# Entry and exit of a feed-forward block reordered in a one-core fp32 transformer layer

## What was changed

Products are listed in a new order: product 5 of block 0 and product 1 of block 1 come ahead of product 6 of block 0, product 5 of block 1 ahead of product 4 of block 0, and the sum of squares' matmuls behind product 3 of block 0. The low part of X1 gets a home of its own (`X1_lo`, in the memory of `vtok`), and is made beside units 0 to 3; the loads of `p_prompt` and `p_sample`, which go to that memory, move behind the last block's product 5. The weight parts of block 0 are made beside units 1 to 4 instead of 3 to 6, and those of block 1 partly beside unit 6. The order of ScalarE's and VectorE's lists for blocks 0 and 1 is written out; `c12` loses its scaling by the norm's root to `gate_scale`; block 0's product 4 is copied to `mid` by ScalarE. At the exit the first down slab is split beside the last block, the second and third each earlier among the parts of `mid`. The core of the diff:

```diff
--- before.py
+++ after.py
@@ -190,9 +190,10 @@
 
 def products():
 
-    out = [(1, 0)]
-    for c in range(FC):
-        out += [(5, c), (6, c), (2, c), (7, c)] + [(1, c + 1)] * (c + 1 < FC) + [(4, c), (3, c)]
+    out = [(1, 0), (5, 0), (1, 1), (6, 0), (2, 0), (7, 0), (5, 1), (4, 0), (3, 0)]
+    for c in range(1, FC):
+        out += [] if c == 1 else [(5, c)]
+        out += [(6, c), (2, c), (7, c)] + [(1, c + 1)] * (c + 1 < FC) + [(4, c), (3, c)]
     return {x: n + 1 for n, x in enumerate(out)}, out
...
-        shapes = [("uT", [P, KC, TT]), ("zT", [P, 14, TT]), ("ring", [P, RING + HI_RING, SLAB]), ("arena", [P, AR])]
+        shapes = [("uT", [P, KC, TT]), ("zT", [P, 14, TT]), ("ring", [P, RING + HI_RING, SLAB]), ("arena", [P, AR]),
+                  ("vtok", [P, 5, 2, P])]
...
+        X1_lo = vtok_r[:, 0:4 * HT].rearrange("p (a b) -> p a b", b=HT)
...
+            if part == "A11" and c == 1:
+                return ar_r(27136, 1, HALF)[:, 0, :]
             return a11_lo if part == "A11" and c >= 2 else w_half(c, part, w_set_lo)
 
...
-            eng.wait_ge(S["kv_out"], 16 * 12)
-            eng.dma_start(ptok[:, 0:4, :], a["p_prompt"].rearrange("l b (t p) d -> p (l b t) d", p=P)).then_inc(S["p_in"], 16)
-            eng.dma_start(ptok[0:NS, 4, :], a["p_sample"].rearrange("l b t d -> (l b t) d")).then_inc(S["p_in"], 16)
...
             eng.wait_ge(*product_done(2, FC - 2))
             load_slab(FIRST_DOWN)
+            eng.wait_ge(*product_done(5, FC - 1))
+            eng.dma_start(ptok[:, 0:4, :], a["p_prompt"].rearrange("l b (t p) d -> p (l b t) d", p=P)).then_inc(S["p_in"], 16)
+            eng.dma_start(ptok[0:NS, 4, :], a["p_sample"].rearrange("l b t d -> (l b t) d")).then_inc(S["p_in"], 16)
             eng.wait_ge(*product_done(2, FC - 1))
             load_slab(FIRST_DOWN + 1)
             eng.wait_ge(*product_done(4, FC - 1))
...
+                if (n, k) == (1, KC - 1):
+                    eng.wait_ge(*past("t_split", 10))
...
@@ -1320,27 +1327,55 @@
                     eng.wait_ge(*past("t_new", k + 1))
                     eng.activation(u_hi[:, k, HT:TT], X1[:, k, :], ACT.Copy).then_inc(S["t_high"], 1)
                 else:
-                    eng.wait_ge(*past("t_new", 3 * k - 6))
+                    eng.wait_ge(*past("t_new", 3 * k - 7))
                     eng.activation(X2_hi[:, k - 4, :], X2[:, k - 4, :], ACT.Copy).then_inc(S["t_high"], 1)
+                for part in {1: ("A11",), 2: ("S1", "S2", "A12"), 3: ("S3", "A22", "S4")}.get(k, ()):
+                    half_high(0, part)
+                if k == 6:
+                    for part in ("A11", "S1", "S2"):
+                        half_high(1, part)
                 if k < KC - HI_RING:
                     high_after(("wo", k))
                 square(1, k)
-                for part in {3: ("A11", "S1"), 4: ("S2", "A12"), 5: ("S3", "A22"), 6: ("S4",)}.get(k, ()):
-                    half_high(0, part)
-                if k == 6:
-                    half_high(1, "A11")
             keep(0, 0, 1, bank_a[0])
             eng.wait_ge(*done(("wo", KC - 1)))
-            eng.wait_ge(*past("t_new", 14))
+            eng.wait_ge(*past("t_new", 15))
             eng.activation(X3_hi, X3, ACT.Copy).then_inc(S["t_high"], 1)
             eng.wait_ge(*past("t_new", 16))
             eng.activation(X4_hi, X4, ACT.Copy).then_inc(S["t_high"], 1)
-            for c in range(FC):
+            half_high(1, "A12")
+            half_high(1, "S3")
+            keep(0, 1, 6, bank_a[0])
+            half_high(1, "A22")
+            half_high(1, "S4")
+            keep(0, 2, 7, bank_a[0])
+            keep(1, 0, 1, bank_a[1])
+            half_high(2, "A11")
+            half_high(2, "S1")
+            eng.wait_ge(*product_done(4, 0))
+            eng.activation(mid[:, 0, 0:HT], bank(bank_a[0])[:, 0:HT], ACT.Copy).then_inc(S["first_kept"], 1)
+            half_high(2, "S2")
+            half_high(2, "A12")
+            for h in range(2):
+                eng.wait_ge(*past("norm_sum", 1))
+                ins = eng.activation(rt[:, h * HT:(h + 1) * HT], bank(norm_banks[h])[:, 0:HT], ACT.Sqrt, bias=eps_t[:, :], scale=1.0 / D)
+            ins.then_inc(S["root_done"], 1)
+            keep(1, 1, 6, bank_a[1])
+            half_high(2, "S3")
+            keep(1, 2, 7, bank_a[1])
+            half_high(2, "A22")
+            half_high(2, "S4")
+            keep(2, 0, 1, bank_a[0])
+            silu(0)
+            first = split_index[step_slab("wo", KC - 1)] + 1
+            for c in range(2, FC):
                 s, more = c % 2, c + 1 < FC
-                if c and more:
+                if more:
                     half_high(c + 1, "A11")
-                if c:
-                    silu(c - 1)
+                silu(c - 1)
+                if not more:
+                    eng.wait_ge(*product_done(3, FC - 2))
+                    weights_high(first)
                 keep(c, 1, 6, bank_a[s])
                 if more:
                     for part in ("S1", "S2", "A12", "S3"):
@@ -1354,23 +1389,17 @@
                     half_high(c + 1, "S4")
                     keep(c + 1, 0, 1, bank_a[1 - s])
                 else:
-                    for m in range(4, 12):
+                    for m in range(4, 8):
                         mid_part(m)
-                if c == 0:
-                    for h in range(2):
-                        eng.wait_ge(*past("norm_sum", 1))
-                        ins = eng.activation(rt[:, h * HT:(h + 1) * HT], bank(norm_banks[h])[:, 0:HT], ACT.Sqrt, bias=eps_t[:, :], scale=1.0 / D)
-                    ins.then_inc(S["root_done"], 1)
-            first = split_index[step_slab("wo", KC - 1)] + 1
-            eng.wait_ge(*product_done(3, FC - 2))
-            weights_high(first)
+                    weights_high(first + 1)
+                    for m in range(8, 12):
+                        mid_part(m)
             silu(FC - 1)
             for m in range(12, 16):
                 mid_part(m)
-            weights_high(first + 1)
+            weights_high(first + 2)
             for m in range(16, FC):
                 mid_part(m)
-            weights_high(first + 2)
...
@@ -1913,23 +1942,25 @@
                     tt(X1[:, k, :], uT[:, k, n2], uT[:, k, n1], ALU.subtract).then_inc(S["t_new"], 1)
                     return
                 j, made = k - 4, 4 + 3 * (k - 4)
+                tt(X2[:, j, :], uT[:, k, n2], X1[:, j, :], ALU.subtract).then_inc(S["t_new"], 1)
                 tt(X3[:, j, :], uT[:, k, n2], uT[:, j, n2], ALU.subtract).then_inc(S["t_new"], 1)
-                tt(X2[:, j, :], uT[:, k, n2], X1[:, j, :], ALU.subtract).then_inc(S["t_new"], 1)
-                eng.wait_ge(*past("t_new", made + 2))
-                eng.wait_ge(*past("t_high", j + 1))
-                tt(uT_r[:, j, n2], X1[:, j, :], f32(u_hi[:, j, n2]), ALU.subtract).then_inc(S["t_split"], 1)
-                eng.wait_ge(*past("t_split", max(1, 2 * j)))
+                eng.wait_ge(*past("t_new", made + 1))
+                eng.wait_ge(*past("t_split", j + 1))
                 tt(X4[:, j, :], uT[:, k, n1], X2[:, j, :], ALU.subtract).then_inc(S["t_new"], 1)
 
             def t_low(k):
 
-                cols = slice(0, HT) if k < 4 else slice(0, TT)
                 eng.wait_ge(S["u_high"], KC + k + 1)
-                eng.wait_ge(*past("t_new", k + 1 if k < 4 else 3 * k - 5))
-                tt(uT_r[:, k, cols], uT[:, k, cols], f32(u_hi[:, k, cols]), ALU.subtract).then_inc(S["normed"], 1)
-                if k >= 4:
+                if k < 4:
+                    eng.wait_ge(*past("t_new", k + 1))
+                    tt(uT_r[:, k, 0:HT], uT[:, k, 0:HT], f32(u_hi[:, k, 0:HT]), ALU.subtract).then_inc(S["normed"], 1)
                     eng.wait_ge(*past("t_high", k + 1))
-                    tt(X2_lo[:, k - 4, :], X2[:, k - 4, :], f32(X2_hi[:, k - 4, :]), ALU.subtract).then_inc(S["t_split"], 1)
+                    tt(X1_lo[:, k, :], X1[:, k, :], f32(u_hi[:, k, HT:TT]), ALU.subtract).then_inc(S["t_split"], 1)
+                    return
+                eng.wait_ge(*past("t_high", k + 1))
...
 
                 eng.wait_ge(*past("half_high", half_count(c, part)))
                 if part == "A11":
-                    if c < 2:
-                        eng.wait_ge(*past("weights_summed", 4 * c + 3))
+                    if c == 0:
+                        eng.wait_ge(*past("weights_summed", 3))
                     elif c >= 3:
                         eng.wait_ge(*product_done(1, c - 1))
-                    else:
+                    elif c == 2:
                         eng.wait_ge(*past("norm_sum", 1))
                 else:
-                    eng.wait_ge(*past("weights_summed", 4 * c + (4 if part in ("S2", "A12", "S4") else 3)))
+                    eng.wait_ge(*past("weights_summed", 4 * c + {"S1": 2, "S3": 3, "A22": 3}.get(part, 4)))
```

(108 more changed lines are left out.)

## The computation

```python
def layer_back(h, outs, ng, so, mg, p_l, lw):
...
    h = h + (mg[:, :, 0] * a + mg[:, :, 1] * s) @ lw['w_o']
    f = rmsnorm(h, lw['ffn_norm'])
    h = h + (jax.nn.silu(f @ lw['w_ffn_gate']) * (f @ lw['w_ffn_up'])) @ lw['w_ffn_down']
    g = jax.nn.sigmoid(rmsnorm(h, lw['ple_norm']) @ lw['w_ple_gate'])
    return h + g * (p_l @ lw['w_ple'])
```

## The kernel as it stood

| | |
|---|---|
| median of 3 executions | 1093.23 us |
| the profiled execution | 1092.62 us, span 1090.8 us |
| mean granted TensorE clock | 0.978 |
| busy: PE / PEld | 1039.9 us (95%) / 988.3 us (91%) |
| busy: DVE / ACT / POOL | 647.5 us (59%) / 479.3 us (44%) / 253.7 us (23%) |
| chain that ended last | PE 85%, DVE 6%, ACT 4% |

### Its profile

The page is one execution under the profiler, slowest core; times in us unless marked ns, Lnnn a source line. Parts: engine busy times, 40 slices in busy tenths (PEclk is TensorE's granted clock), DMA queues, the critical chain, the costliest instruction groups (busy, mean ns, idle before and its releaser), DMA issues.

```text
span 1090.8 us, 20592 instructions
## 1 busy us (share of the span) xinstructions
PE 1039.9 (95%) x8381; PEld 988.3 (91%) x8381; DVE 647.5 (59%) x1323; ACT 479.3 (44%) x884; POOL 253.7 (23%) x131
## 2 busy tenths in 40 slices
PE   5999999999999999988999989999999899999997
PEld 4899999998999976655899989999999899999997
DVE  5897886104432237763486799889889861110643
ACT  5456322345233167865423455545555641222322
POOL 3432422332000001031434500000000044445350
PEclk8999999999999899999999989999999989999998
DMA  9544273866339006247724123333333323233302
GB/s 232 132 112 99 78 236 91 258 197 228 103 69 109 1 1 217 103 136 220 213 82 133 41 57 96 98 98 97 97 109 99 104 68 88 87 93 92 108 9 82
DMA packets 164585, 124.75 MB, mean 114 GB/s; under 512 B 21187, under 2 KB 153771, under 8 KB 162700
## 3 DMA queue, kind: packets, MB, share of 16 engines
q1 hardware_dynamic: 160828, 106.63, 35.7%
q0 software_dynamic: 3456, 16.78, 4.5%
q10 hardware_dynamic: 208, 0.03, 0.0%
HBM read 109.66 MB, written 15.69 MB: 115 GB/s over the span
## 4 chain that ended last, share of the span: by engine, by line
PE 85%; DVE 6%; ACT 4%; issue 2%; DMA 2%; SPq 2%; POOL 0%; ACTq 0%; DVEq 0%
PE pair L2113 12%; PE pair L2115 12%; PE pair L2114 12%; PE pair L2296 10%; PE pair L2298 10%; PE pair L2297 10%; PE pair L2120 3%; PE pair L2466 2%; DVE arena L1424 1%; PE pair L2443 1%; PE pair L2453 1%; DMA ring<-in_w_in 1%; PE pair L2291 1%; DVE arena_r L1424 1%; SPq L693 1%
## 5 line engine op out<-in xcount | busy, mean ns | idle before, releaser
L858 POOL TENSOR_TENSOR ring_r<-ring,ring_r 128x1024 fp32r<-128x1024 f32 (+2 forms) x79 | 189.9, 2406 | 545.5 <-ACT ring_r L972 522.2
L2113 PE MATMUL pair<-arena_r,ring_r 128*128 128x272 f32 (+1 forms) x976 | 285.6, 293 | 8.7 <-POOL ring_r L858 4.9
L2115 PE MATMUL pair<-arena_r,ring_r 128*128 128x272 f32 (+1 forms) x976 | 283.2, 290 | 0.0
L2113 PEld LDWEIGHTS pair<-arena_r,ring_r 128*128 128x128 f32 (+1 forms) x976 | 183.2, 188 | 9.8 <-issue 7.4
L2115 PEld LDWEIGHTS pair<-arena_r,ring_r 128*128 128x128 f32 (+1 forms) x976 | 183.0, 188 | 0.4
L2114 PE MATMUL pair<-uT_r,ring_r 128*128 128x272 f32 (+1 forms) x592 | 170.3, 288 | 0.0
L2114 PE MATMUL pair<-arena_r,ring_r 128*128 128x272 f32 x480 | 139.1, 290 | 0.0
L972 ACT ACTIVATE ring_r<-ring 128x1024 fp32r<-128x1024 f32 (+2 forms) x79 | 80.7, 1024 | 103.0 <-PE pair L2115 80.3
L2114 PEld LDWEIGHTS pair<-uT_r,ring_r 128*128 128x128 f32 (+1 forms) x592 | 110.2, 186 | 0.6
L1424 DVE TENSOR_TENSOR arena<-arena 128x256 f32<-128x256 f32 (+6 forms) x150 | 93.7, 647 | 2.6
L2296 PE MATMUL pair<-arena_r 128*128 128x256 f32 (+2 forms) x324 | 95.1, 294 | 0.0
(11 more groups left out here) (385 smaller groups left out, 2394.0 us busy)
## 6 DMA issues: line engine op xcount, KB each, us to landing
ring<-in_w_in SPq DMA_DIRECT2D x26, 512.0 KB, 4.4
ring<-in_w_ffn_gate SPq DMA_DIRECT2D x21, 512.0 KB, 3.9
ring<-in_w_ffn_up SPq DMA_DIRECT2D x21, 512.0 KB, 3.9
ring<-in_w_ffn_down SPq DMA_DIRECT2D x16, 512.0 KB, 4.2
gate_spill<-arena SPq DMA_DIRECT2D x16, 272.0 KB, 4.7
ring<-in_w_o SPq DMA_DIRECT2D x8, 512.0 KB, 4.1
ring<-in_w_ple_gate SPq DMA_DIRECT2D x8, 512.0 KB, 4.1
arena<-gate_spill SPq DMA_DIRECT2D x2, 1904.0 KB, 11.8
```

The lines of the kernel that those rows point to most:

```text
L858: eng.tensor_tensor(ring_r[:, n % RING, 0:slab_size(n)], ring[:, n % RING, 0:slab_size(n)], hi, ALU.subtract).then_inc(S["slab_split"], 1)
L2113: eng.matmul(out, w_hi, x_hi(k)[:, cols], start=n == 0, stop=False)
L2115: ins = eng.matmul(out, w_lo, x_hi(k)[:, cols], start=False, stop=n == len(steps) - 1)
```

## Timing with the edit

The changed kernel took 1088.72 us (median of 10 executions, 1085.31 to 1091.88) where the kernel before took 1094.31 us beside it. That is a gain of 4.7 us where 9.7 us were forecast. On a second chip, where it ran again, the ratio was 0.9938 (0.9922 to 0.9954). The profiled execution took 1088.36 us, span 1086.5 us.

What follows compares the result with a forecast made beforehand. The prediction took TensorE to bound the kernel around both changed places; 6.3 us at the exit plus 3.4 us at the entry made 9.7 us, giving 1083.5 us, from 1078.5 to 1089.

Steps and rivals of the forecast that it cites:

- a stop of TensorE at the exit with a slow stretch behind it: Entering the down product: TensorE waits 4.9 us for GpSimd's first split, then runs at about half clock; 6.6 us are there.
- the first slab's split under the last block removes that wait: At the FFN's exit: the split moves under the last block, the wait and most of the slow stretch go; 6.3 us back.
- the products that need no last unit cover the wait for VectorE at the entry: Entering the FFN: three products (36 matmuls, 4.5 us) cover the 3.3 us wait; 3.4 of 7.5 us expected back.
- a new wait of 2 to 3.5 us appears before block 0's product on S3 (product 7): At the entry: ScalarE copies its bank behind block 1's S3 high part; TensorE idles 2 to 3.5 us, then a half-clock stretch.

## Looking back

### Why the prediction was wrong at the exit and right only in size at the entry

The main cause of the small gain: at the way out of the FFN, VectorE's low parts of mid and GpSimd's splits of the down slabs hold each other up for nearly as long as they overlap, and whichever engine loses makes TensorE stop, after which TensorE runs at half clock for a while (granted clock 0.72 over 882 to 888 us in the first profile, 0.54 in the second). From the last block's product 4 to the first down unit the kernel before took 26.95 us; the changed kernel saved 2.2 us of it in one profile and 0.4 us in another. With nothing changed but the turns that the two engines take (VectorE halts for the third slab's split, GpSimd holds the fourth until mid is done) it saved 6.5 us, of which 5.6 us are left by the second down unit, as one wait of 0.7 us for the fourth split comes in between; the kernel took 1084.02 us instead of 1087.12 us on the same chip.

- **That there was a stop of TensorE at the exit with a slow stretch behind it, some 6.6 us in all.** Right. From the last block's product 4 to the first down unit the kernel before took 26.95 us; in the kernel with the turns arranged, where TensorE does not stop inside this stretch, it took 20.46 us, so 6.5 us were there.
- **That the first slab's split under the last block removes that wait, and 6.3 us come back.** The first half was right: the split ran at 859.9 us, and the wait of 4.9 us was gone. The second half is the step that failed, the term of the sum that was mis-sized: it measured 2.2 us (24.75 us) and 0.4 us (26.55 us), and 2.0 us by the time of a kernel with the exit's change alone (1092.56 us, ratio 0.9982, 0.9966 to 0.9998). The step took the first slab for all that TensorE waited for. With TensorE some 5 us ahead, the third slab and mid's last low parts are wanted sooner too, and they are made at the same time on engines that hold each other up. In one execution a split of 768 columns, 1.84 us alone, took 7.56 us and TensorE waited 2.8 us; in another the split took 1.88 us, ten low parts beside three splits took 12.5 us instead of 6.5 us, and TensorE waited 3.2 us.
- **What could have been read beforehand.** The trace of the kernel before shows it in its exit: beside two splits that took 2.57 and 2.38 us, four low parts took 6.99 us where four others took 2.62 us, in GpSimd's and VectorE's timelines:

```profile
871.20 2.57 POOL L858 TENSOR_TENSOR ring_r<-ring,ring_r 128x1024 fp32r<-128x1024 f32 x1 [238.57 <-ACT ring_r L972]
874.89 2.38 POOL L858 TENSOR_TENSOR ring_r<-ring,ring_r 128x1024 fp32r<-128x1024 f32 x1 [1.11 <-ACT ring_r L972]
```

```profile
867.21 2.62 DVE L1424 TENSOR_TENSOR arena_r<-arena,arena_r 128x544 fp32r<-128x544 f32 x4
...
870.86 6.99 DVE L1424 TENSOR_TENSOR arena_r<-arena,arena_r 128x544 fp32r<-128x544 f32 x4
```

  There TensorE had no wait for VectorE, as it still stood waiting for the first split. The Trainium skill says why ("SBUF — State Buffer", section "Who interferes with whom"): a VectorE instruction with two inputs in SBUF contends with a GpSimd instruction that reads SBUF, and the order of issue decides which of them blocks. The runs agree on the contention: both the low parts and the splits have two inputs in SBUF, and the same program had GpSimd blocked (7.56 us) in one execution and VectorE (12.5 us) in another. They do not agree on the order: in the first, the split had begun at 874.20 us and was still kept out by low parts that began after it, to about 879.9 us (its end at 881.76 us less 1.84 us).
- **That the products that need no last unit cover the wait for VectorE at the entry and bring about 3.4 us.** Right in size; the wait went from 3.3 us to 2.1 us and was not covered whole. From the add of wo unit 3 to the last block's product 4 the kernel before took 264.45 us; six profiles with the new entry took 260.86 or 260.87 us five times (3.6 us less) and 262.20 us once. With the entry's change alone the kernel took 1090.24 us, ratio 0.9968 (0.9954 to 0.9982).
- **That a new wait of 2 to 3.5 us appears before block 0's product on S3 (product 7), because its bank is copied aside late, and keeps the rest.** Half right. That wait is there, but with 0.3 us in four profiles and 1.8 us in one; the larger stop, 2.1 us, is on the low part of X2, which was not forecast. Nor does that copy bound the entry: with it made one place earlier the stretch stayed at 260.86 us. In the execution with 1.8 us TensorE ran at full clock up to that wait and at half clock behind it (product 7's 12 matmuls took 2.7 us instead of 1.6 us), in the others at half clock ahead of it, where TensorE would have waited anyway; that is where its 1.3 us went. In all five profiles with 260.86 or 260.87 us product 6 of block 1 starts 40.6 us after the add of wo unit 3, whether or not the copy is moved, as its own bank's copy waits for a sum that VectorE makes late; so VectorE's list sets the pace up to there. No run moved that sum, and what it would bring is open.
- **The forecast of 1083.5 us.** It stood for the stop at the exit removed with nearly all of its slow stretch, and for less than half of the loss at the entry. With the turns at the exit arranged, and the entry as in the changed kernel, the kernel took 1084.02 us (ratio 0.9917, 0.9900 to 0.9935), which agrees with the forecast within the interval; so the missing part is the contention at the exit, as far as the interval tells.

### What to carry to other kernels

When a wait is to be removed, list what else the waiting engine will want in the time that it gains, and on which engines that is made; a removed wait of 4.9 us brought 2 us because the next two inputs were made by a pair of engines that held each other up. Where VectorE and GpSimd both work on SBUF just ahead of a bottleneck, give each its turn with a semaphore, in the order in which the results are wanted: waits added to both engines made this kernel 3.1 us faster (1084.02 us instead of 1087.12 us). Read two profiles of the same kernel before one is explained: here the same kernel lost its time at the same place in two opposite ways.

### What the runs showed of the hardware that was not expected

Between an unbroken row of VectorE instructions and one waiting GpSimd instruction the same order did not hold in every profile. In one, GpSimd's split waited through some ten low parts, 5.7 us (7.56 us less the 1.84 us that it takes alone); in another, at the same place in the same program, it was served within 0.1 us (1.88 us), and VectorE lost 6.0 us over the row, to this split and two more. Two kernels with the same lists at this place went the first way (7.55 us in each), and the one profile that went the second way is from another chip. It is not the chip alone: on the chip of those two kernels, VectorE was the one held up when it alone halted for one split (eight low parts took 9.6 us instead of 5.2 us beside the next two splits). What decides is open. A stop of TensorE of 2.1 us at the entry was followed by half clock within 0.9 us in five executions (granted clock 0.50 from 633.4 to 636.2 us in the changed kernel's second profile), and in one by 24 matmuls at full clock (1.00 from 632 to 635 us), with the clock falling only after a second stop of 1.8 us (0.52 from 637.2 to 640.2 us).
